# Router by token tile, table arithmetic spread between weight splits, and expert sums begun with the residual rows

**Profiler page.** The page is one execution under the profiler, slowest core; times in us unless marked ns, Lnnn a source line. Parts: engine busy times, 40 slices in busy tenths (PEclk is TensorE's granted clock), DMA queues, the critical chain, the costliest instruction groups (busy, mean ns, idle before and its releaser), DMA issues.

```text
span 1833.3 us, 22271 instructions
## 1 busy us (share of the span) xinstructions
PE 1677.1 (91%) x7695; PEld 1313.9 (72%) x7695; DVE 1358.7 (74%) x1224; ACT 1121.5 (61%) x1035; POOL 357.9 (20%) x453
## 2 busy tenths in 40 slices
PE   7999999999897957999999999999999999999982
PEld 6877668888784736876777777777777777767761
DVE  4444662345323758899999999999999999999994
ACT  4235554334224224778877877877887877787872
POOL 5002321000000106321221221222222122122111
PEclk9999999999999968999999999999999999999996
DMA  9221213235330435999999999999999999999983
GB/s 322 85 92 64 93 64 132 93 115 203 118 95 1 146 125 192 328 386 393 375 406 378 375 405 388 377 402 380 377 400 392 381 395 383 380 395 394 380 340 106
DMA packets 110112, 497.57 MB, mean 271 GB/s; under 512 B 9365, under 2 KB 9434, under 8 KB 77194
## 3 DMA queue, kind: packets, MB, share of 16 engines
q1 hardware_dynamic: 98752, 459.30, 64.7%
q0 software_dynamic: 9824, 32.54, 7.0%
q10 hardware_dynamic: 1482, 5.01, 0.7%
HBM read 476.44 MB, written 20.38 MB: 271 GB/s over the span
## 4 chain that ended last, share of the span: by engine, by line
PE 73%; ACT 9%; DVE 8%; issue 6%; DMA 4%; ACTq 0%; SPq 0%; DVEq 0%; POOLq 0%; POOL 0%
PE ps L2107 18%; PE ps L2058 9%; PE ps L2127 9%; PE ps L1706 7%; PE ps L1708 7%; PE ps L1707 7%; ACT whi L1040 5%; DVE wlo L1447 3%; DMA raw<-in_w_gu 2%; PE ps L1829 2%; PE ps L1831 2%; PE ps L1833 2%; PE ps L1856 1%; PE ps L2023 1%; PE ps L1897 1%
## 5 line engine op out<-in xcount | busy, mean ns | idle before, releaser
L1447 DVE TENSOR_TENSOR wlo<-raw,whi 128x2048 fp32r<-128x2048 f32 x380 | 851.3, 2287 | 78.3 <-ACT whi L1040 78.0
L1040 ACT ACTIVATE whi<-raw 128x2048 fp32r<-128x2048 f32 x380 | 711.8, 1911 | 105.4 <-PE ps L2107 87.7
L1194 DVE TENSOR_TENSOR wlo<-raw,whi 128x2048 fp32r<-128x2048 f32 x52 | 119.5, 2322 | 160.1 <-ACT whi L800 159.9
L2107 PE MATMUL ps<-whi,xhi 128*128 128x512 f32 x544 | 153.5, 405 | 8.9 <-DVE wlo L1447 8.7
L2058 PE MATMUL ps<-whi,xhl 128*128 128x512 f32 x480 | 142.5, 421 | 19.8 <-DVE wlo L1447 19.8
L2107 PE MATMUL ps<-wlo,xhi 128*128 128x512 f32 x544 | 147.6, 394 | 0.0
L2107 PE MATMUL ps<-whi,xlo 128*128 128x512 f32 x544 | 147.2, 393 | 0.0
L800 ACT ACTIVATE whi<-raw 128x2048 fp32r<-128x2048 f32 x52 | 98.0, 1917 | 71.8 <-DVE branch L1345 29.5
L2058 PE MATMUL ps<-wlo,xhl 128*128 128x512 f32 x480 | 136.8, 409 | 0.0
L2058 PEld LDWEIGHTS ps<-whi,xhl 128*128 128x128 f32 x480 | 93.2, 201 | 50.1 <-DVE wlo L1447 29.0
L2107 PEld LDWEIGHTS ps<-whi,xhi 128*128 128x128 f32 x544 | 102.7, 192 | 32.3 <-DVE wlo L1447 8.0
(11 more groups left out here) (379 smaller groups left out, 2995.6 us busy)
## 6 DMA issues: line engine op xcount, KB each, us to landing
raw<-in_w_gu SPq DMA_DIRECT2D x256, 1024.0 KB, 8.6
raw<-in_w_down SPq DMA_DIRECT2D x128, 1024.0 KB, 8.7
raw<-in_w_in SPq DMA_DIRECT2D x14, 1024.0 KB, 9.8
raw<-in_w_gate SPq DMA_DIRECT2D x8, 1024.0 KB, 5.1
raw<-in_w_xkv SPq DMA_DIRECT2D x8, 1024.0 KB, 5.1
raw<-in_w_attn_up SPq DMA_DIRECT2D x4, 1024.0 KB, 5.1
raw<-in_w_out SPq DMA_DIRECT2D x4, 1024.0 KB, 5.6
raw<-in_w_xq SPq DMA_DIRECT2D x4, 1024.0 KB, 6.5
```

Of the source, the lines that this page charges most:

```text
L1040: s.activation(whi[:, m % RING, :], raws[m % RAWS], ACT.Copy).then_inc(hi_done, 1)
L1194: v_.tensor_tensor(wlo[:, u % RING, :], raw[:, u % RING, :], whi[:, u % RING, :].bitcast(F32), ALU.subtract).then_inc(lo_done, 1)
L1447: v_.tensor_tensor(wlo[:, m % RING, :], raws[m % RAWS], whi[:, m % RING, :].bitcast(F32), ALU.subtract).then_inc(lo_done, 1)
L2107: mm = t_.matmul(ps[:, n, :], a[:, k, :], w[:, slot, n * 512:(n + 1) * 512], start=False, stop=k == KT - 1 and a is xlo)
```

**Timings so far.**

| what | us |
|---|---|
| median of the timed runs | 1834.7 |
| profiled execution, its time | 1835.04 |
| profiled execution, its span | 1833.3 |
| TensorE busy in the span | 1677.1 (91%) |
| VectorE busy in the span | 1358.7 (74%) |
| ScalarE busy in the span | 1121.5 (61%) |
| residual sum of the second half of `xo` begins (VectorE) | 642.22 |
| first index cast (VectorE) | 674.07 |
| low split of the fifth unit of the first expert begins | 703.63 |
| last `fin` begins (VectorE, two tiles) | 1827.67 |

**Computes.**

```python
x = x + memory_cross_attention(rms_norm(x, norm_x_g), m, w_xq, w_xkv, w_xo)
hf = rms_norm(x, norm_ffn_g)              # x * rsqrt(mean(x*x) + eps) * g
logits = hf @ w_router + b_router         # 512 x 32
top_val, top_idx = top_k(logits, 4)
gates = softmax(top_val)
x = x + sum over the 4 chosen experts of gates * expert(hf)
    # gu = hf @ w_gu[e] + b_gu[e]; act = clamped SwiGLU(gu); act @ w_down[e] + b_down[e]
out = rms_norm(x, final_norm_g)
```

**Modification.**

- The router works on the residual rows `X` as they are, one tile of 128 tokens at a time: the gain of the norm is multiplied into `wr`, and the root is multiplied in when the logits leave PSUM. The turned rows (`xT`) are kept for two tiles. Logits come out with tokens on partitions.
- The projection `xo` makes tile 2, then turns tiles 0 and 1, then makes tile 3.
- The roots of the norm before the experts and of the last norm are computed by GpSimd with a power, one tile at a time.
- The chosen experts come from `match_replace` and a comparison; the index search and `hot` come later.
- VectorE's table arithmetic is interleaved with the low splits of units 4 to 9 of the first expert; the control row and a memset are moved behind the turns of the next experts. The third expert's first-slot products move into the first expert's gate-up.
- `moe_rows` begins with `X`, not with zeros, and the last sum with `X` is gone.

```diff
 TensorE
-            dense_by_tokens(OF["xo"], oThi, oTlo, xo_first)
-            turn(OF["xo"][0].bank, hf_tile, hf_ready, 0, hfT_ps, (dve_emptied, OF["xo"][1].emptied))
-            for k in range(KT):
-                pe.wait_ge(hfT_ready, k + 1)
-                mm = t_.matmul(ps[0:E, ROUTER, :], wr[:, k, :], hfT[:, k, :], start=k == 0, stop=k == KT - 1)
-            pe.wait_ge(rlT_ready, 1)
-            for t in range(TT):
-                mm = t_.transpose(ps[:, TURNED, t * E:(t + 1) * E], logitT[:, t * P:(t + 1) * P], ident[0:E, 0:E])
+            def turn_tile(t):
+                pe.wait_ge(x_summed, t + 1)
+                for k in range(KT):
+                    tr = t_.transpose(ps[:, 4 + 2 * (t % 2) + k // 4, k % 4 * P:(k % 4 + 1) * P],
+                                      X[:, t, k * P:(k + 1) * P], ident[:, :])
+            def tile_logits(t):
+                pe.wait_ge(xT_ready, t + 1)
+                for k in range(KT):
+                    mm = t_.matmul(ps[:, LOGITS[t], t * E:(t + 1) * E], xT[:, t % 2, k, :], wr[:, k, :], start=k == 0,
+                                   stop=k == KT - 1)
+                mm.then_inc(rl_ps, 1)
...
+            xo_tile(2, False).then_inc(xo_third, 1)
+            turn_tile(0)
+            turn_tile(1)
+            xo_tile(3, True)
+            pe.wait_ge(wr_scaled, 1)
+            turn_tile(2)
+            tile_logits(0)
+            tile_logits(1)
+            turn_tile(3)
+            tile_logits(2)
+            tile_logits(3)
-            pe.wait_ge(first_ready, 2)
-            first_slots(2, 4)
+                    if k == 2 and third:
+                        pe.wait_ge(first_ready, 2)
+                        first_slots(2, 4)
 VectorE
+            v_.tensor_tensor(wr[:, :, :], wr[:, :, :], vecT[:, gain:gain + KT].unsqueeze(2).broadcast_to([P, KT, E]),
+                             ALU.mult).then_inc(wr_scaled, 1)
+                link(v_.scalar_tensor_tensor(out=logit[:, t, :], in0=ps[:, LOGITS[t], t * E:(t + 1) * E],
+                                             scalar=stat[:, NORM_FFN, t:t + 1], in1=brt[:, :], op0=ALU.mult,
+                                             op1=ALU.add))
+                link(v_.max(top8[:, t, :], logit[:, t, :]))
+                link(v_.match_replace(nth[:, t, :], top8[:, t, :], logit[:, t, :], -3.0e38))
+            v_.tensor_tensor(chosenb[:, :, :], nth[:, :, :], logit[:, :, :], ALU.not_equal).then_inc(chosen_ready, 1)
...
+            lo(4, U + 5)
+            first_index(2, 4)
...
+            lo(5, U + 6)
...
+            lo(6, U + 7)
...
+            lo(7, U + 8)
...
+            lo(8, U + 9)
...
+            lo(9, U + 10)
...
-            for j in range(4, 12):
-                if j == 10:
-                    gate(1, U + 8, between=lambda: x_part(2))
-                lo(j, U + j + 1)
+            gate(1, U + 8, between=lambda: x_part(2))
+            lo(10, U + 11)
+            lo(11, U + 12)
...
-                v_.tensor_tensor(X[:, t, :], X[:, t, :], added[:, t, :], ALU.add).then_inc(fin_sq, 1)
-                rstd(stat[:, NORM_OUT, t:t + 2], D)
+                dve.wait_ge(out_rstd, t + 1)
+                v_.scalar_tensor_tensor(out=fin[:, t, :], in0=added[:, t, :], scalar=stat[:, NORM_OUT, t:t + 1],
+                                        in1=gain_out[:, :], op0=ALU.mult, op1=ALU.mult).then_inc(fin_ready, 1)
 GpSimd
+            for t in range(TT):
+                pool.wait_ge(sq_done, SQ_BEFORE[NORM_FFN] + t + 1)
+                g.tensor_scalar(stat[:, NORM_FFN, t:t + 1], stat[:, NORM_FFN, t:t + 1], 1.0 / D, EPS, ALU.mult, ALU.add
+                                ).then_inc(ffn_mean, 1)
+                pool.wait_ge(ffn_mean, t + 1)
+                g.tensor_tensor(stat[:, NORM_FFN, t:t + 1], stat[:, NORM_FFN, t:t + 1], mhalf[:, :], ALU.pow
+                                ).then_inc(ffn_rstd, 1)
 ScalarE
-                act.dma_start(moe_rows[t * P:(t + 1) * P, :], zeros[:, :]).then_inc(rows_zeroed, 16)
+                act.dma_start(moe_rows[t * P:(t + 1) * P, :], X[:, t, :]).then_inc(rows_filled, 16)
 SyncE (loads)
+            sp.wait_ge(rl_ps, TT)
+            gate_up_unit(0, RING + 1, RING + 1)
```

More of the change, by code:

```diff
@@ L50 @@
 LOWER = slice(SLOTS_L, P)
+LOGITS = (0, 0, 1, 2)
 EXTRA = 25
@@ L196, in build @@
         oTlo = at("oTlo", 112, [P, KT, T], F32R)
-        hfa, hfb = at("hfa", 136, [P, 2, D]), at("hfb", 96, [P, 2, D])
-        hf_tile = [hfa[:, 0, :], hfa[:, 1, :], hfb[:, 0, :], hfb[:, 1, :]]
-        hfT = at("hfT", 112, [P, KT, T])
+        hfa = at("hfa", 136, [P, 2, D])
+        hf_tile = [hfa[:, t % 2, :] for t in range(TT)]
+        xT = at("xT", 152, [P, 2, KT, P])
         x_raw = at("x_raw", 128, [P, TT, D])
@@ L315, in build @@
         nth = later("nth", [P, TT, E])
-        logitT = at("logitT", 202, [E, T])
         assert late[0] <= 204 * KB
@@ L394, in build @@
             sem(n) for n in ("xl_ps", "xneg", "xexp", "xp_ready", "xpT_ps", "xpT_ready", "xo_ps", "xo_hi", "xo_lo"))
-        bias3_ready, hf_ready, hf_stored, hfT_ps, hfT_ready = (
-            sem(n) for n in ("bias3_ready", "hf_ready", "hf_stored", "hfT_ps", "hfT_ready"))
+        bias3_ready, hf_ready, hf_stored, xT_ps, xT_ready, xT_half = (
+            sem(n) for n in ("bias3_ready", "hf_ready", "hf_stored", "xT_ps", "xT_ready", "xT_half"))
+        x_summed, ffn_mean, ffn_rstd, wr_scaled = (sem(n) for n in ("x_summed", "ffn_mean", "ffn_rstd", "wr_scaled"))
         rl_ps, top_sub, top_exp, chosen_ready, rank_ps, count_ps, dest_ready, ctl_ready = (
@@ L401, in build @@
         late_const = sem("late_const")
-        out_first, xo_first = sem("out_first"), sem("xo_first")
-        rlT_ps, rlT_ready = sem("rlT_ps"), sem("rlT_ready")
+        out_mean, out_rstd = sem("out_mean"), sem("out_rstd")
+        out_first, xo_first, xo_third = sem("out_first"), sem("xo_first"), sem("xo_third")
         first_sel_ready, first_ps, first_ready = sem("first_sel_ready"), sem("first_ps"), sem("first_ready")
@@ L485, in _ @@
             sp.wait_ge(bias3_ready, 1)
-            for k in range(RING, RAWS):
-                gate_up_unit(0, k, k)
+            gate_up_unit(0, RING, RING)
+            sp.wait_ge(rl_ps, TT)
+            gate_up_unit(0, RING + 1, RING + 1)
             for k in range(RAWS, KT):
@@ L664, in gather @@
                 g.tensor_copy(idx_cur[:, :], slots[:, bass.ds(block_column, 1), 0]).then_inc(idx_copied, 1)
-                pool.wait_ge(rows_zeroed, 16 * (TT + 2))
+                pool.wait_ge(rows_filled, 16 * (TT + 2))
                 pool.wait_ge(hf_stored, 16 * TT)
@@ L709, in _ @@
             select(sel_dn, 0, sel_dn_ready)
+            for t in range(TT):
[5 more added lines that the diff above has]
+                                ).then_inc(ffn_rstd, 1)
+            pool.wait_ge(unit_used, OF["xo"][-1].end_unit)
+            for operand in (xhi, xlo, ahi):
+                g.memset(operand[:, :, CAP:].bitcast(F32), 0.0).then_inc(pads_zeroed, 1)
             pool.wait_ge(hf_stored, 16 * TT)
-            pool.wait_ge(rlT_ps, 1)
-            for operand in (xhi, xlo, ahi, alo):
-                g.memset(operand[:, :, CAP:].bitcast(F32), 0.0).then_inc(pads_zeroed, 1)
+            g.memset(alo[:, :, CAP:].bitcast(F32), 0.0).then_inc(pads_zeroed, 1)
             g.memset(sel_gu_l[:, SLOTS_L:], 0.0).then_inc(pads_zeroed, 1)
@@ L785, in _ @@
             g.memset(mark[:, 1:2], 0.0).then_inc(moe_done, 1)
+            for t in range(TT):
+                pool.wait_ge(sq_done, 3 * TT + 2 + t + 1)
+                g.tensor_scalar(stat[:, NORM_OUT, t:t + 1], stat[:, NORM_OUT, t:t + 1], 1.0 / D, EPS, ALU.mult, ALU.add
+                                ).then_inc(out_mean, 1)
+                pool.wait_ge(out_mean, t + 1)
+                g.tensor_tensor(stat[:, NORM_OUT, t:t + 1], stat[:, NORM_OUT, t:t + 1], mhalf[:, :], ALU.pow
+                                ).then_inc(out_rstd, 1)
         @block.scalar
@@ L930, in _ @@
             act.wait_ge(zeros_ready, 1)
-            for t in range(TT):
-                act.dma_start(moe_rows[t * P:(t + 1) * P, :], zeros[:, :]).then_inc(rows_zeroed, 16)
-            act.dma_start(moe_rows[T:, :], zeros[0:CAP, :]).then_inc(rows_zeroed, 16)
-            act.dma_start(hf_rows[T:, :], zeros[0:CAP, :]).then_inc(rows_zeroed, 16)
+            act.dma_start(moe_rows[T:, :], zeros[0:CAP, :]).then_inc(rows_filled, 16)
+            act.dma_start(hf_rows[T:, :], zeros[0:CAP, :]).then_inc(rows_filled, 16)
             for i in range(4):
@@ L944, in _ @@
             act.wait_ge(mem_in, 16 * (MEM // P))
-            act.wait_ge(rows_zeroed, 16 * (TT + 2))
+            act.wait_ge(rows_filled, 32)
             squares(NORM_MEM, range(MEM // P), lambda t: mem_raw[:, t, :], junk_mem[:, :])
@@ L1013, in _, with square_ffn, store_hf, turned_x @@
             act.wait_ge(bias3_ready, 1)
[L1014 to L1019, removed]
+            def square_ffn(t):
+                act.wait_ge(x_summed, t + 1)
```

(216 more changed lines are left out.)

14 lines of the change are left out of this document (2 added, 12 removed).

**Outcome.** Run time stayed within half a per cent, down by 0.16%.

| | before | after |
|---|---|---|
| median of the timed runs, us (12 runs each) | 1833.87 | 1830.05 |
| ratio after to before | | 0.9984, 95% interval 0.9976 to 0.9992 |
| profiled execution: time / span, us | 1835.04 / 1833.3 | 1832.43 / 1830.5 |
| last expert rows landed to end of span, us | 21.35 | 21.14 |

The change gained 2.9 us (1833.87 x 0.0016; 1.5 to 4.4 by the interval) where 18 were forecast. The two profiled spans differ by 2.8 us, about as much as the medians' ratio gives, so the two traces can be read for the difference; single executions of one kernel lie 5 to 7 us apart.

The account below looks back on a forecast made before the run. The prediction took one serial chain, from cross-attention output through router and first gather to expert weights, as the bound, not TensorE's work or weight loads. Sum: 1834.7 - 19 - 6 + 5 + 2 = 1816.7, said as 1817 us, range 1809 to 1827.

Parts of the forecast that it names:

- The serial chain sets the time: Cross-attention output to expert weights: one serial chain binds; from the first expert's gate an earlier start should be kept.
- The front of the chain: Router to first gather: first index and first expert product about 17 us earlier, from 685.08 to about 668.
- The table arithmetic between the weight splits: First expert: 7.79 us TensorE gap closes, gate about 700, second expert's bias products near 703 instead of 722.24; 19 us saved.
- The table comes no earlier and takes back 5 us: First weighting: ScalarE wants the slot table at 744 and holds up later splits; prepared units hide 11 us, 5 us lost.
- Two us for control arithmetic and a memset: VectorE's busy turns: control arithmetic and a memset moved there lose 2 us more.
- The tail: 6 us: Last norm: residual sums and two long root chains go; last scaling, from 1827.67, about 6 us earlier.
- The strongest way to the other side: Slot table, sixteen scattered writes against weight loads, lands 25 us later, blocks ScalarE, end near 1840; slower given 0.03.

**Why the prediction was wrong.**

The main cause of the small gain is one moved memset. The change put the zeroing of a buffer that TensorE needs before its first two-pass expert, one with few tokens, behind four weight splits in VectorE's queue; TensorE stood 8.06 us for it. The lead over the kernel before, counted at the start of ScalarE's gate function in each expert's turn, fell from 9.85 to 1.45 us in that turn. With this memset alone put back ahead of the turn, the kernel took 1821.5 us instead of 1830.0, and the ratio to the kernel before went from 0.9984 to 0.9941.

The steps of the prediction, one by one:

- **The serial chain sets the time, and a lead in it is kept.** Right as to the lead. With the memset early a lead of 9.0 us at the fourth expert's gate was 9.5 us at the last one, 956 us later.
- **The front of the chain: first products at 668 instead of 685.** They came at 673.8. The first index was cast at 660.36, 13.7 us earlier than the 674.07 of before, but the gather behind it needed 9.5 us where it had needed 4.0 to 4.1: it is now issued while the DMA engines move 342 to 407 GB/s. Storing the residual rows later did not help (the gather took 9.8 us, the kernel 1830.1 us); that the weight loads, which the change holds until just before this gather, are the cause is argued, not shown.
- **The table arithmetic between the weight splits, gate at about 700, second expert at 703.** The gap of 7.79 us in the first expert's products closed as said. The gate started at 705.06 and the second expert's bias products at 707.55, so 14.7 us were saved and not 19; VectorE stood 5.93 us for the late gather before it could go on.
- **The table comes no earlier and takes back 5 us, through ScalarE's splits.** The table was late as said, its load issued only 3.0 us earlier, and 5.8 us of lead were lost in that turn; the path was another one. ScalarE did wait 5.73 us for the table before it first weighted an expert's output rows, but the split behind that came in time: TensorE went on to the fifth weight unit of the turn without a wait. TensorE stood 4.04 us at the start of the turn, for the copy of a bias selector behind the table's load in GpSimd's queue, and restarted slowly (2.27 us for four products, later 1.08). That the size came out near 5 us was in part luck. With this copy moved in between the table's writes the time did not fall: the table landed 3.5 to 3.7 us later, and TensorE waited 5.2 to 5.7 us in mid-product for the split that stands behind it.
- **Two us for control arithmetic and a memset in busy VectorE turns.** This is the step that failed most. It priced the memset, 1.76 us long in the trace, as VectorE's time alone, and did not ask who waits for it nor what stands before it in the queue. The price was 8.4 us. The Trainium skill, in "PSUM — Partial Sum Buffer", section "Engine vs sequencer instructions", says that the queues of VectorE and GpSimd are strictly first in, first out; the trace agrees, with the memset starting at 792.53 behind splits that ran from 783.27.
- **The tail: 6 us.** The last scaling did come 4.9 us sooner after the last expert rows, but the end came only 0.2 us sooner (21.14 for 21.35 us). The root had been moved to GpSimd, and GpSimd's closing drain of 9.55 us follows its last instruction and then ends last. With the root back on VectorE the same stretch took 18.6 us; with a single GpSimd memset added behind the last norm of the kernel before, that kernel took 1841.0 us instead of 1832.9.

The account of the two traces: 15.7 us of lead at the second gate, less 5.8 for the table, less 8.4 for the memset, plus 1.1 that comes back until the last expert rows (a lead of 2.6 there), plus 0.2 in the tail, is 2.8, the difference of the spans. The memset and the root were put back each alone (7.9 and 2.8 us less); no run has both. The strongest way to the other side, the table landing 25 us later, did not come: its load was issued 3.0 us earlier.

**What to carry to other kernels.**

When an instruction is moved into a stretch in which its engine has room, ask which other engine waits for it and what now stands before it in the same queue; a busy-time sum sees neither. Before giving GpSimd the last small step of a kernel, look at how long its closing drain is in the trace and what covers it. When one wait on TensorE is removed without gain, look for the next wait in the same turn, and whether the move has lengthened it: here the selector's copy, moved between the table's writes, made the table later.

**What the runs showed of the hardware.**

- GpSimd's closing drain took 9.05 to 9.55 us in all eight kernels, SyncE's 13 ns, ScalarE's 1.13 to 1.14 us. The Trainium skill, in "VectorE: DVE Perf Modes", section "The DRAIN you can't avoid", speaks of runtime drains of about 12 ns on all five engines; SyncE's is of that size, GpSimd's is not, and for the drain at the end of this kernel the measurement decides; whether it is one of the runtime's no run shows.
- GpSimd's scale step on a 128 x 1 column took 0.19 us alone, but 1.29 us when VectorE's scaling of a 128 x 1024 tile ran beside it: the step of 1819.40 ended at 1820.69, and that scaling (from 1819.35) at 1820.64; the two tiles before went the same way (steps ended at 1816.68 and 1818.69, scalings at 1816.62 and 1818.64). The Trainium skill, in "GPSIMD Engine Reference", section "Key points", names shared SBUF interfaces, with contention where a VectorE instruction reads two SBUF inputs, as this scaling does; the trace agrees.
- A wait's named releaser can be an engine that was long through: the end barrier's 5.0 and 6.3 us were put down to TensorE's queue, and belonged to GpSimd's.
